# The down matrices of expert pairs 1 to 14 sent for from ScalarE's DMA queue

## The edit

The loads of the down matrices of pairs 1 to 14 leave SyncE's list. ScalarE issues them instead: on seeing that the down block of pair i has ended, and before it takes the second half of that result out of PSUM, it sends for the down matrices of pair i + 1. Buffers, sizes, conditions and semaphores are the same. Pair 0 and the last pair, whose down matrices have a buffer of their own, stay with SyncE.

```diff
             load("gate", 3, 3, 3 + EPAIRS, 1)
-            load("down", 1, 1, 1 + EPAIRS)
             load("up", 2, 2, 2 + EPAIRS)
-            load("down", 2, 2, 2 + EPAIRS)
             load("up", 3, 3, 3 + EPAIRS)
             load("gate", 4, 4, 4 + EPAIRS, 0)
-            load("down", 3, 3, 3 + EPAIRS)
             with sp.Fori(2, EPAIRS // 2 - 1) as ii:
                 for turn in range(2):
                     i = 2 * ii + turn
                     load("up", i, i, i + EPAIRS)
                     load("gate", i + 1, i + 1, i + 1 + EPAIRS, 1 - turn)
-                    load("down", i, i, i + EPAIRS)
             last = EPAIRS - 1
             load("up", last - 1, last - 1, last - 1 + EPAIRS)
             load("gate", last, last, last + EPAIRS, 1)
-            load("down", last - 1, last - 1, last - 1 + EPAIRS)
...
+            def load_down(i):
+
+                n_down = DE // P
+                for j in range(2):
+                    part = w_d[:, n_down * j:n_down * (j + 1), :].rearrange("p k f -> p (k f)").unsqueeze(1)
+                    src = a["w_expert_down"][0].rearrange("e (p k) f -> p e (k f)", p=P)
+                    act.dma_start(part, src[:, bass.ds(i + EPAIRS * j, 1), :]).then_inc(S["wd_in"], 16)
...
-            def expert_pair(i, spare, ahead=True, before=True, over=None, last=False):
+            def expert_pair(i, spare, ahead=True, before=True, over=None, last=False, more_down=True):
...
                     act.wait_ge(S[done], i + 1)
                     if q == 0:
                         act.wait_ge(S["hot_r"], i + 1)
+                    elif more_down:
+                        load_down(i + 1)
...
-            expert_pair(EPAIRS - 2, 0)
-            expert_pair(EPAIRS - 1, 1, ahead=False, last=True)
+            expert_pair(EPAIRS - 2, 0, more_down=False)
+            expert_pair(EPAIRS - 1, 1, ahead=False, last=True, more_down=False)
```

More of the change, by code:

```diff
@@ L1733, in _ @@
                     gate(EPAIRS + j, 0)
-                    expert_pair(EPAIRS + j, 0, ahead=False, over=j)
+                    expert_pair(EPAIRS + j, 0, ahead=False, over=j, more_down=False)
             act.activation(rs3[:, NT:NT + 1], ones[:, 0:1], ACT.Sqrt)
```

## What the kernel has to compute

```python
def run_block(args):              # x_buf: the rows of each expert, in blocks
    xb, e = args
    return (jax.nn.silu(xb @ w_eg[e]) * (xb @ w_eu[e])) @ w_ed[e]

y_buf = lax.map(run_block, (x_buf..., blk_expert)).reshape(cap, D_MODEL)
out = jnp.zeros((T, D_MODEL), jnp.float32).at[t_buf].add(y_buf.astype(jnp.float32) * w_buf[:, None])
# w_eg, w_eu: (32, 1024, 512), w_ed: (32, 512, 1024)
```

## Baseline

| | |
|---|---|
| median of 3 runs | 1168.21 us |
| the profiled execution | 1165.47 us, span 1163.7 us |
| TensorE matmul busy | 1093.1 us, 94% of the span |
| ScalarE busy | 325.3 us, 28% |
| granted clock of TensorE | 0.982 mean |
| DMA queue of SyncE | 250.36 MB, of 263.40 MB in all |
| chain that ended last | PE 67%, DMA 20% (the up matrices 19%), DVE 8% |
| first matmul of an up or gate block, waiting for the up matrices | 20.4 us in 10 waits |
| first matmul of a down block, waiting for the down matrices | 1.9 us in 4 waits |

### One profiled run, no edit

The page is one execution under the profiler, slowest core; times in us unless marked ns, Lnnn a source line. Parts: engine busy times, 40 slices in busy tenths (PEclk is TensorE's granted clock), DMA queues, the critical chain, the costliest instruction groups (busy, mean ns, idle before and its releaser), DMA issues.

```text
span 1163.7 us, 16551 instructions
## 1 busy us (share of the span) xinstructions
PE 1093.1 (94%) x6568; PEld 769.8 (66%) x6568; DVE 540.8 (46%) x987; ACT 325.3 (28%) x544; POOL 206.3 (18%) x217
## 2 busy tenths in 40 slices
PE   6999999999999999999999579999999989988997
PEld 4898878879888899999999533444333434333343
DVE  8524778743466555434345722333333333322336
ACT  5313433443565543343331201111011111111013
POOL 1001333234132455622210000000000000000000
PEclk9999999999999999999999779999999999999999
DMA  6331111111211221142291689899999999999992
GB/s 266 114 114 55 55 55 38 55 55 43 99 55 55 74 74 55 64 155 91 75 355 69 261 321 424 350 428 428 428 427 426 428 428 428 428 427 428 427 406 89
DMA packets 32786, 263.40 MB, mean 226 GB/s; under 512 B 4912, under 2 KB 5040, under 8 KB 19664
## 3 DMA queue, kind: packets, MB, share of 16 engines
q1 hardware_dynamic: 27520, 250.36, 53.5%
q0 software_dynamic: 2784, 6.44, 1.5%
q10 hardware_dynamic: 2416, 5.69, 1.3%
HBM read 258.50 MB, written 7.64 MB: 229 GB/s over the span
## 4 chain that ended last, share of the span: by engine, by line
PE 67%; DMA 20%; DVE 8%; issue 2%; ACT 2%; SPq 0%; POOL 0%; DVEq 0%; ACTq 0%; POOLq 0%
DMA arena<-in_w_expert_up 19%; PE za L1189 14%; PE pj L820 11%; PE pj L821 11%; PE pj L822 11%; PE zb L1204 4%; PE pj L854 2%; DVE arena L1961 1%; PE zb L970 1%; PE pj L826 1%; PE zb L1074 1%; PE pj L827 1%; PE ms L1111 1%; PE oa L998 1%; PE za L1050 1%
## 5 line engine op out<-in xcount | busy, mean ns | idle before, releaser
L1189 PE MATMUL za<-arena 128*64 128x512 f32 x1024 | 232.6, 608 | 22.2 <-DMA arena<-in_w_expert_up 20.4
L820 PE MATMUL pj<-u_high_r,ring_r 128*128 128x288 f32 x736 | 223.3, 303 | 0.1
L821 PE MATMUL pj<-u_rest_r,ring_r 128*128 128x288 f32 x736 | 216.7, 294 | 0.0
L822 PE MATMUL pj<-u_high_r,ring_r 128*128 128x288 f32 x736 | 216.7, 294 | 0.0
L1189 PEld LDWEIGHTS za<-arena 128*64 128x64 f32 x1024 | 73.6, 139 | 172.0 <-issue 140.9
L820 PEld LDWEIGHTS pj<-u_high_r,ring_r 128*128 128x128 f32 x736 | 138.1, 188 | 12.9 <-issue 10.9
L821 PEld LDWEIGHTS pj<-u_rest_r,ring_r 128*128 128x128 f32 x736 | 138.2, 188 | 0.6
L822 PEld LDWEIGHTS pj<-u_high_r,ring_r 128*128 128x128 f32 x736 | 138.0, 188 | 0.0
L1798 DVE TENSOR_TENSOR ring_r<-ring,ring_r 128x1024 fp32r<-128x1024 f32 x62 | 78.1, 1265 | 89.8 <-ACT ring_r L1367 89.8
L1204 PE MATMUL zb<-arena 128*64 128x512 f32 x512 | 113.6, 595 | 4.3 <-DMA arena<-in_w_expert_down 1.9
L1204 PEld LDWEIGHTS zb<-arena 128*64 128x64 f32 x512 | 36.2, 137 | 74.7 <-issue 71.9
(11 more groups left out here) (448 smaller groups left out, 1961.4 us busy)
## 6 DMA issues: line engine op xcount, KB each, us to landing
arena<-in_w_expert_gate SPq DMA_DIRECT2D x32, 2048.0 KB, 26.5
arena<-in_w_expert_down SPq DMA_DIRECT2D x32, 2048.0 KB, 17.1
arena<-in_w_expert_up SPq DMA_DIRECT2D x28, 2048.0 KB, 18.3
ring<-in_unit_tiles SPq DMA_DIRECT2D x62, 512.0 KB, 3.3
arena<-in_w_expert_up SPq DMA_DIRECT2D x4, 1024.0 KB, 17.1
x_flat<-in_x_cols SPq DMA_DIRECT2D x4, 512.0 KB, 7.4
ring<-in_v_tiles SPq DMA_DIRECT2D x2, 1024.0 KB, 8.1
arena<-in_unit_tiles SPq DMA_DIRECT2D x4, 512.0 KB, 3.3
```

The source lines that it names most:

```text
L820: pe.matmul(out, left[0], right[0], start=k == 0, stop=False)
L821: pe.matmul(out, left[0], right[1], start=False, stop=False)
L822: return pe.matmul(out, left[1], right[0], start=False, stop=k == last - 1)
L1189: m = pe.matmul(za[j * BLK:(j + 1) * BLK, b, :], xT[spare][:, k, j * BLK:(j + 1) * BLK], rhs, start=k == 0, stop=k == KD - 1)
```

## Expected

The prediction took the expert stage as bound first by TensorE, from about 800 us by transfers at 428 GB/s. Slips of 2.3 us (down block 1) and 3 us (last gate block) sum to 5.3 us: 1173.5 us, range 1168.8 to 1178.5.

## Measured

The edit hardly moved the run time (+0.5%).

The changed kernel takes 1172.21 us (median of 6 runs, 1170.74 to 1175.21) against 1168.1 us for the kernel before (median of 6). The ratio is 1.005, 95% interval 1.0039 to 1.006: slower by about 0.5%.

What follows compares the result with a forecast made beforehand.

Steps and rivals of the forecast that it cites:

- the second queue takes away the order of the transfers: Expert stage: a down pair, behind the gate pair in one queue, shares the engines with it from a second, about half each.
- down block 1 is about 2.3 us late and shifts the transfers behind it: Start of expert stage: down pair 1 lands about 736 at half rate; its block, next down load and idle gap slip 2.3 us.
- the last gate pair arrives about 3 us late, since it shares with down pair 14: Tail: the last gate pair's other 6 us take up to 12 when shared; its block starts about 3 us late, without slack.
- in the stage, waits on gate pairs replace waits on up pairs: Between the two places: waits on gate pairs only replace the 2 to 2.5 us waits on up pairs.
- the forecast sum of 5.3 us: Whole kernel: 2.3 us at down block 1 plus 3 us at the last gate block.
- the sharing hits the gate pairs: Expert stage and tail: down pairs share with gate pairs, so gate blocks wait; the last starts about 3 us late.
- the 0.8 us of issue on ScalarE lies under a 7 us up block: Expert stage: ScalarE's 0.8 us of issuing is hidden under a 7 us up block.
- two queues do not make the transfers denser: Rival, over 390 us bound by transfers: 1% denser gives back 3.9 us, 1164.3 us; chance of faster 0.07.

## Looking back

### Why the prediction was right about the time and wrong about where it is lost

Predicted were 1173.5 us (1168.8 to 1178.5), slower; measured were 1172.21 us, ratio 1.005.

**The main cause, as forecast in kind:** the second queue takes away the order of the transfers. Two kernels were compared on one chip, both with ScalarE's code for unused overflow pairs left out. With the later expert loads all in one queue, but ScalarE's, the kernel took 1166.95 us, where before took 1165.9 (ratio 1.0008, 0.9997 to 1.0019); with the down pairs alone in ScalarE's queue, as in the change, it took 1174.04 us (ratio 1.0059, 1.0041 to 1.0076). ScalarE issued more in the faster of the two. Neither the number of bytes nor the rate of the stage rises with a second queue. In one queue the load that is needed next arrives next, at the full rate. With two, it shares with one that is needed later: the first lands later, and the second lands earlier than its block can use it.

The second matrix of a down pair, for which the down block waits, landed 5.1 us behind the first in the kernel before and 10.0 us behind it in the changed one (medians of pairs 1 to 14). How the bytes went in the changed kernel, by queue (packets, MB, share of the 16 engines), in the four windows 800 to 804, 804 to 812, 812 to 820 and 820 to 826 us; q1 is SyncE's, q10 ScalarE's, q0 GpSimd's row gather:

```profile
q1 hardware_dynamic: 115, 1.69, 99.1%
...
q10 hardware_dynamic: 173, 2.61, 76.4%
q1 hardware_dynamic: 67, 0.84, 24.6%
...
q1 hardware_dynamic: 110, 1.74, 51.1%
q10 hardware_dynamic: 95, 1.43, 41.9%
q0 software_dynamic: 81, 0.23, 7.2%
...
q1 hardware_dynamic: 168, 2.41, 94.4%
q10 hardware_dynamic: 20, 0.16, 6.5%
q0 software_dynamic: 63, 0.01, 1.1%
```

Down pair 4 was sent for at 800.96 us. For 3 us nothing of it moved; then it shared with the end of a gate pair and soon had the engines almost alone; from 812 it shared them with the next up pair, which had been sent for at 807.69, and with the row gather. The last of its 4.19 MB came after 820. The Trainium skill, "DMA: Bandwidth & Descriptors", section "Queues, rings and completion order", says that each DMA engine goes round the queues that have work, packet by packet; the 1.74 and 1.43 MB side by side agree. TensorE's timeline of the changed kernel, down block 3, up block 4, gate block 5, down block 4:

```profile
793.70 7.09 PE L1199 MATMUL zb<-arena 128*64 128x512 f32 x32 [2.77 <-DMA arena<-in_w_expert_down]
800.62 7.04 PE L1184 MATMUL za<-arena 128*64 128x512 f32 x32
811.47 7.09 PE L1184 MATMUL za<-arena 128*64 128x512 f32 x32
824.48 7.09 PE L1199 MATMUL zb<-arena 128*64 128x512 f32 x32 [3.38 <-DMA arena<-in_w_expert_down]
```

The gate block waited for no load, the down block 3.38 us.

**What made part of the slip last.** Where loads arrive in time again, a late TensorE catches up. What it can't get back is time in which the DMA engines had too little to do. In 400 us from the start of down block 0 the changed kernel moved 167.5 MB, the kernel before 168.7 (windows with the columns of the profile before, the last one GB/s; before, then after):

```profile
706.17:1106.17 400.00, 376.44 (x1734) 155.32 (x1735) 133.26 (x226) 42.54 (x67) 15.59 (x26) 0.99 1.00 422
707.71:1107.71 400.00, 372.93 (x1716) 156.74 (x1718) 132.70 (x225) 42.62 (x67) 15.58 (x26) 0.98 0.99 419
```

At 428 GB/s the missing 1.2 MB are about 2.7 us (an estimate from these numbers) of the 3.75 us by which the last down block is late. 0.3 MB were missing after the first 50 us, and about 0.6 MB are missing from 1068 to 1098 us, 407 GB/s against 428. There down block 12 had waited 3.99 us and then ran 9.70 us in place of 7.09, so its buffer came free late: when down pair 13 was sent for, at 1076.49 us, the other queue was running empty. With only one matrix of each down pair moved to ScalarE's queue nothing was missing (168.7 MB), and that kernel's last down block was still 5.43 us late. It was level at up block 14 (-0.13 us) and lost all of it at the last gate block, which waited 3.81 us and ran 8.78 us in place of 7.09. So the lost order costs in two ways, by a block near the end that waits, and by buffers that come free too late to keep the engines full.

**Step: down block 1 is about 2.3 us late and shifts the transfers behind it.** Right in kind, too large: it was 0.79 us late, counted from the start of down block 0, and the next load 0.8 us with it. The 0.3 MB missing after 50 us are the transfer time lost by it, about 0.7 us at 428 GB/s.

**Step: the last gate pair arrives about 3 us late, since it shares with down pair 14.** This is the step that failed. Gate block 15 started 10.86 us behind up block 14, where before it was 10.89: not late at all. I had taken the gate pair to be only 3.8 us on its way when a down load joins it. By then TensorE was already behind, so the gate pair was further along: of its 4.19 MB only about 1.8 were still to come when down pair 14 was sent for at 1104.07 us, and 1.23 of these had come by 1107 us, before the first byte of the down pair.

**Step: in the stage, waits on gate pairs replace waits on up pairs.** The other half of the same error. The waits went to the down pairs, 25.6 us in 8 against 22.3 us before on up and down pairs together. Down block 3 waited 2.77 us at a place where before nothing waited, TensorE was 3.2 to 6.9 us behind from there on, and 3.75 us at the last piece of the last down block. That the forecast sum of 5.3 us stood close to the measured 4.1 us between the medians is in part luck: of its 2.3 us for the first down block 0.79 came, of its 3 us for the last gate block nothing, and waits on down pairs in the stage, which it had at nothing, made up the rest.

That it is a slip and not a price per pair showed when only pairs 1 to 7 were moved: TensorE fell 7.66 us behind by up block 7 and was 0.38 us behind by gate block 10, soon after the order of before returned. With only pairs 8 to 14 moved it was level up to up block 8 (0.14 us) and 7.34 us behind at up block 9.

**Step: the sharing hits the gate pairs** did happen in another arrangement: with one matrix of each down pair in ScalarE's queue the gate blocks waited 20.4 us in 7, no down block waited for its load, and the kernel took 1172.09 us (ratio to before 1.0041). With only pairs 8 to 14 moved gate block 9 waited 7.99 us. So which load loses by sharing is a matter of a few microseconds of phase; that one does was what held.

**Steps that held:** the 0.8 us of issue on ScalarE lies under a 7 us up block (the one-queue kernel issues three times as much and lost nothing in the stage), and two queues do not make the transfers denser, which would have been the way to be faster: 425 to 429 GB/s in most windows of 30 us, and 421 and 407 GB/s in the two in which the queues ran short.

What stays open is the size in a single run. The slip swings between 3.2 and 6.9 us from pair to pair, and what stands at the last pair is what counts: 3.75 us in the profiled execution of the changed kernel, 7.13 us in that of the same kernel with ScalarE's code for unused overflow pairs left out. No run shows why those two differ.

### What to carry to other kernels

Where the DMA engines are full, the order of a single queue is a schedule: it gives the whole rate to the load that is needed next. Before splitting such a stream over two issuing engines, ask for each load what it will share with and whether its block has that much slack; a second queue adds no bandwidth. Judge by which block waits, by how far a block has slipped and by the bytes moved up to then, not by the median time from issue to landing: it fell for all three kinds of load here while the kernel became slower, because the first matrix of a down pair came sooner and the second, which the block waits for, did not.

### What the runs showed of the hardware beside that

- A load on a queue with nothing ahead of it took about 3 us from its issue to its first bytes while the other queue kept the engines full (issued at 800.96 us, no byte of that queue before 804 us). In one queue the load in front covers the same start-up: the kernel before shows no gap at its issues, 426 to 431 GB/s in every window from 748 to 1098 us.
- A longer ScalarE program cost 2.39 us at one jump in the tail, over code that never runs. It is visible only as idle time put down to "issue" in front of the first instruction behind the jump. Of the eight kernels the three with the longest ScalarE programs had it (2.37 to 2.39 us), the others waited 0.19 us at most, and leaving out the skipped code removed it. In the totals it would have hidden the answer.
- After a wait of 3.99 us on its load, down block 12 of the changed kernel took 9.70 us in place of 7.09, and the granted clock, 1.00 from 1062 to 1065 us, was 0.54 from 1065 to 1066, in the wait, and 0.50 from 1066 to 1070 us: the lower of TensorE's two levels, 1.2 and 2.4 GHz. In the eight profiles each of the 29 expert blocks from down block 0 on that ran longer than 8.5 us had just waited for a load, 1.85 to 7.99 us; 26 others waited as long and were not slowed (up block 14 of the kernel before waited 2.51 us and ran 7.09). So a wait can cost more than itself.
